# A ring of three split units, 34 raw places, roots taken by token, and second bank first in the value products

### Which function is being tuned?

```python
def rms_norm(x, g):
    xf = x.astype(jnp.float32)
    y = xf * lax.rsqrt(jnp.mean(xf * xf, axis=-1, keepdims=True) + RMS_EPS)
    return (y * g.astype(jnp.float32)).astype(x.dtype)

def swiglu(h, w_in, w_out):
    u = h @ w_in
    gate, up = u[..., :D_FF], u[..., D_FF:]
    return (jax.nn.silu(gate) * up) @ w_out

for layer in range(DEPTH):
    h = h + 0.5 * swiglu(rms_norm(h, g_ffn1[layer]), w_ffn1_in[layer], w_ffn1_out[layer])
    u = rms_norm(h, g_mix[layer])
    i = layer // 2
    if layer % 2 == 0:
        h = h + attn_mixer(u, w_attn_in[i], b_forget[i], w_attn_out[i])
    else:
        h = h + pool_mixer(u, w_pool[i], pool_scale[i])
    h = h + 0.5 * swiglu(rms_norm(h, g_ffn2[layer]), w_ffn2_in[layer], w_ffn2_out[layer])
return rms_norm(h, g_final)[:, N_META:]
```

### Which lines change?

The ring of split units shrinks from four units to three, and the room goes to four more raw places (11 from the start in place of 7, 34 in all in place of 30). Small tiles move into room that is free at their time, among them the forget gate's weights and the pad row, which are loaded later. The input comes in five transfers in place of eight, followed by the 128 columns of the identity, ahead of the first weights. In the opening the sums of squares are taken by six small matmuls with tokens on partitions, rooted and inverted as columns, and spread by six matmuls into PSUM, from which the normed tiles are made; the split of unit 3 moves behind the product of unit 0. In the value stage the small tail copy goes first, with a semaphore of its own, and each value product makes its first two blocks of the second bank before it waits for the large copy and turns to the first bank.

```diff
-RAW = 7
+RAW = 11
 FREED = 6
 MORE = 8
 KV = 9
-RING = 4
+RING = 3
...
-WARM = (9, 6)
+WARM = (11, 2)
+X_PARTS = ((0, 2), (2, 4), (4, 6), (6, 7), (7, 8))
+TOKENS = [(e * HALF + a, n) for a, n in ((0, P), (P, P)) for e in range(2)] + [(e * HALF + 2 * P, HALF - 2 * P) for e in range(2)]
...
-            for k in range(DK):
-                sp.dma_start(h[:, k, :], xT[:, k, :]).then_inc(x_landed[k], 16)
+            for i, (a, b) in enumerate(X_PARTS):
+                sp.dma_start(h[:, a:b, :], xT[:, a:b, :]).then_inc(x_landed[i], 16)
+            sp.dma_start(ident, consts_d[:, 0:P]).then_inc(ident_landed, 16)
...
+                pe.wait_ge(x_normed, DK)
                 for u in (2, 3):
...
-            column_sums(3)
+            for j, (t0, n) in enumerate(TOKENS):
+                mm = nc.tensor.matmul(psum[3][0:n, 0, j:j + 1], sumsq[:, t0:t0 + n], ones[:, 0:1], start=True, stop=True)
+            mm.then_inc(sums_done, 1)
+            pe.wait_ge(ident_landed, 16)
+            pe.wait_ge(rinv_ready, 1)
+            for j, (t0, n) in enumerate(TOKENS):
+                at = t0 % HALF
+                mm = nc.tensor.matmul(psum[2][:, t0 // HALF, at:at + n], rinv_cols[0:n, j:j + 1].to_broadcast([n, P]),
+                                      ident[0:n, 0:n], start=True, stop=True)
+            mm.then_inc(rinv_spread, 1)
             keep_warm(WARM[1])
...
                 elif i > 1:
-                    pe.wait_ge(v_ready, i)
-                for k in range(DK):
+                    pe.wait_ge(v_tail, i)
+                whi, wlo = ring_of(step_of(u))
+                for e in (1, 0):
+                    if e == 0 and i > 1:
+                        pe.wait_ge(v_ready, i)
+                    for k in range(2):
+                        blk = slice(k * P, (k + 1) * P)
+                        for w, a in ((whi, x_hi), (whi, x_lo), (wlo, x_hi)):
+                            nc.tensor.matmul(psum[2 if i == 1 else 0][:, e, 0:HALF], w[:, blk],
+                                             a[:, k, e * HALF:(e + 1) * HALF],
+                                             start=(k == 0 and w is whi and a is x_hi), stop=False)
+                for k in range(2, DK):
...
-            column_root(0, 3)
+            act.wait_ge(sums_done, 1)
+            nc.scalar.activation(root_cols[:, 0:4], psum[3][:, 0, 0:4], ACT.Sqrt, scale=1.0 / D, bias=eps_col[:, 0:1])
+            rest = TOKENS[-1][1]
+            nc.scalar.activation(root_cols[0:rest, 4:6], psum[3][0:rest, 0, 4:6], ACT.Sqrt, scale=1.0 / D,
+                                 bias=eps_col[0:rest, 0:1]).then_inc(root_ready, 1)
...
-                if k in (0, 2, 4):
+                if k in (0, 2):
                     high_steps(2 + k // 2)
+            before_result_of(1)
             combined_high(1)
...
-                nc.vector.scalar_tensor_tensor(to, h[:, k, :], gain(G_FFN1, k), rinv[:, :], ALU.mult, ALU.mult)\
+                nc.vector.scalar_tensor_tensor(two(to), two(h[:, k, :]), gain(G_FFN1, k), pair(2), ALU.mult, ALU.mult)\
...
-            column_rinv(0)
+            dve.wait_ge(root_ready, 1)
+            rest = TOKENS[-1][1]
+            nc.vector.reciprocal(rinv_cols[:, 0:4], root_cols[:, 0:4])
+            nc.vector.reciprocal(rinv_cols[0:rest, 4:6], root_cols[0:rest, 4:6]).then_inc(rinv_ready, 1)
             dve.wait_ge(gains_landed, 16)
+            dve.wait_ge(rinv_spread, 1)
...
-                if k in (1, 3, 5):
+                if k in (1, 3):
                     low_steps(2 + k // 2)
+            before_result_of(1)
             combine_x(1)
...
-                nc.vector.tensor_copy(v_of(i)[:, 0:4, :], psum[0][0:KTILE, 0, :].rearrange("p (j c) -> p j c", j=4))
-                nc.vector.tensor_copy(v_of(i)[0:kn, 4, :], psum[0][0:kn, 1, 0:P]).then_inc(v_ready, 1)
+                nc.vector.tensor_copy(v_of(i)[0:kn, 4, :], psum[0][0:kn, 1, 0:P]).then_inc(v_tail, 1)
+                nc.vector.tensor_copy(v_of(i)[:, 0:4, :], psum[0][0:KTILE, 0, :].rearrange("p (j c) -> p j c", j=4))\
+                  .then_inc(v_ready, 1)
```

More of the change, by code:

```diff
@@ L201, in trunk @@
         rinv = sb("rinv", [P, T])
-        consts = sb("consts", [P, C_COLS])
+        consts = sb("consts", [P, C_SEL])
         ones = sb("ones", [P, P])
@@ L206, in trunk @@
         eps_col = sb("eps_col", [P, 1])
-        wf = sb("wf", [P, DK * NH])
-        wf_hi = sb("wf_hi", [P, DK * NH], F32R)
-        wf_lo = sb("wf_lo", [P, DK * NH], F32R)
         bf_col = sb("bf_col", [NH, 1])
-        pad_row = sb("pad_row", [NH, T])
+        root_cols = sb("root_cols", [P, len(TOKENS)])
+        rinv_cols = sb("rinv_cols", [P, len(TOKENS)])
         stats = sb("stats", [Q, 2, 3])
@@ L214, in trunk @@
         h_tok = sb("h_tok", [Q, D])
-        o_hi = sb("o_hi", [P, O_SPLIT, Q], F32R)
-        o_lo = sb("o_lo", [P, O_SPLIT, Q], F32R)
-        o_all = sb("o_all", [P, DK, Q])
         sums = ExitStack()
@@ L222, in trunk @@
         sums.close()
+        outs = ExitStack()
+        o_all = sb("o_all", [P, DK, Q], F32, outs)
+        outs.close()
         fg, fg_l, decay = square[0:NH, 0, :], square[0:NH, 1, :], sumsq[0:NH, :]
@@ L234, in trunk @@
         probs = [sb(f"probs{i}", [Q, T], F32, mixing) for i in range(2)]
-        sb("mixing_gap", [P, T], F32, mixing)
+        o_hi = sb("o_hi", [P, O_SPLIT, Q], F32R, mixing)
+        o_lo = sb("o_lo", [P, O_SPLIT, Q], F32R, mixing)
+        sb("mixing_gap", [P, T - 2 * O_SPLIT * Q], F32, mixing)
         turned = sb("turned", [KTILE, 2 * NKT * 2 * Q], F32, mixing)
@@ L298, in trunk @@
         freed_raw = sb("freed_raw", [P, FREED, UNIT])
+        wf = sb("wf", [P, DK * NH])
+        wf_hi = sb("wf_hi", [P, DK * NH], F32R)
+        wf_lo = sb("wf_lo", [P, DK * NH], F32R)
         ident = consts[:, C_IDENT:C_IDENT + P]
@@ L308, in trunk @@
         unit_done = sem("unit_done")
-        x_landed = [sem(f"x_landed{k}") for k in range(DK)]
+        x_landed = [sem(f"x_landed{k}") for k in range(len(X_PARTS))]
+        ident_landed, rinv_spread = sem("ident_landed"), sem("rinv_spread")
         consts_landed = sem("consts_landed")
         gains_landed = sem("gains_landed")
-        fg_landed = sem("fg_landed")
+        fg_landed, pad_landed = sem("fg_landed"), sem("pad_landed")
         rows_landed = sem("rows_landed")
@@ L330, in trunk @@
         q_out, q_turned, q_ready = sem("q_out"), sem("q_turned"), sem("q_ready")
-        v_turned, v_ready = sem("v_turned"), sem("v_ready")
+        v_turned, v_tail, v_ready = sem("v_turned"), sem("v_tail"), sem("v_ready")
         stick_s_done, fox_s_done = sem("stick_s_done"), sem("fox_s_done")
@@ L372, in k_of @@
             return kv[:, m, 0:T]
+        pad_row = kv[0:NH, DK - 1, T:2 * T]
+        sel = h_tok[0:NH, 0:NH * Q]
         def v_of(m):
@@ L466, in _ @@
                 if u == 4:
-                    sp.dma_start(consts[:, :], consts_d).then_inc(consts_landed, 16)
+                    sp.dma_start(consts[:, P:C_SEL], consts_d[:, P:C_SEL]).then_inc(consts_landed, 16)
             for e in range(2):
@@ L477, in _ @@
             pool.wait_ge(consts_landed, 16)
+            pool.dma_start(bf_col[:, :], b_fg).then_inc(fg_landed, 16)
+            pool.dma_start(sel, consts_d[0:NH, C_SEL:C_COLS]).then_inc(fg_landed, 16)
+            pool.wait_ge(unit_done, K_AT - DK)
             pool.dma_start(wf[:, :], w_fg).then_inc(fg_landed, 16)
-            pool.dma_start(bf_col[:, :], b_fg).then_inc(fg_landed, 16)
-            pool.dma_start(pad_row[:, :], pad).then_inc(fg_landed, 16)
+            pool.wait_ge(unit_done, K_AT)
+            pool.dma_start(pad_row, pad).then_inc(pad_landed, 16)
             pool.wait_ge(out_done, 2)
@@ L550, in keep_warm @@
                 for _ in range(n):
-                    nc.tensor.matmul(psum[2][:, 0, :], ones[:, :], gate_s[:, 0:512], start=True, stop=True)
+                    nc.tensor.matmul(psum[1][:, 0, :], ones[:, :], gate_s[:, 0:512], start=True, stop=True)
             def group(b, l, g):
@@ L1064, in _ @@
             nc.scalar.preload_act_table_set("sqrt_and_others")
-            for k in range(DK):
-                act.wait_ge(x_landed[k], 16)
-                squares(0, k)
+            for i, (a, b) in enumerate(X_PARTS):
+                act.wait_ge(x_landed[i], 16)
+                for k in range(a, b):
+                    squares(0, k)
             act.wait_ge(set_up, 2)
             high_steps(1)
-            column_root(0, 3)
+            act.wait_ge(sums_done, 1)
[3 more added lines that the diff above has]
+                                 bias=eps_col[0:rest, 0:1]).then_inc(root_ready, 1)
             nc.scalar.preload_act_table_set("silu_and_others")
@@ L1094, in _ @@
             act.wait_ge(consts_landed, 16)
-            nc.scalar.activation(sel_r[:, :, :], consts[0:NH, C_SEL:C_SEL + NH * Q].rearrange("p (a q) -> p a q", a=NH),
+            nc.scalar.activation(sel_r[:, :, :], sel.rearrange("p (a q) -> p a q", a=NH),
```

(3 more changed lines are left out.)

### What did one profiled run look like?

How to read it: one execution, slowest core, us unless ns; L and a number is a source line. 1 busy time by engine, 2 the same in 40 slices (tenths; PEclk the granted TensorE clock), 3 DMA queues, 4 the chain that set the end, 5 groups by cost and what they waited for, 6 DMA issues and landing times.

```text
span 850.4 us, 13696 instructions; the slowest of 8 cores (847.5 to 850.4 us)
## 1 busy us (share of the span) xinstructions
PE 802.6 (94%) x5459; PEld 646.7 (76%) x5459; DVE 561.6 (66%) x788; ACT 434.3 (51%) x703; POOL 4.3 (1%) x13
## 2 busy tenths in 40 slices
PE   8889999999999999999999999999999999987675
PEld 3889999999999999999998888566665666641111
DVE  5989954599853598676447666589998999820001
ACT  4556632366641366544325444588888888710001
POOL 0000000000000000000000000000000000000000
PEclk9899999999999999999999999999999999999999
DMA  8513362133352132672227233999999999999995
GB/s 245 165 51 100 99 172 77 50 100 100 100 163 86 50 94 75 167 236 77 90 86 221 76 100 100 272 328 329 317 337 312 328 337 316 332 319 330 320 336 171
DMA packets 45309, 160.84 MB, mean 189 GB/s; under 512 B 5288, under 2 KB 5544, under 8 KB 45248
## 3 DMA queue, kind: packets, MB, share of 16 engines
q1 hardware_dynamic: 44800, 159.28, 59.8%
q0 software_dynamic: 288, 0.57, 0.2%
q10 hardware_dynamic: 160, 0.13, 0.0%
HBM read 159.70 MB, written 0.26 MB: 188 GB/s over the span
## 4 chain that ended last, share of the span: by engine, by line
PE 79%; DMA 10%; DVE 7%; ACT 2%; issue 1%; SPq 1%; DVEq 0%; ACTq 0%
PE pair L587 23%; PE pair L621 15%; PE pair L816 14%; PE pair L503 11%; PE pair L840 7%; DMA more_raw<-weights 5%; DMA kv_raw<-weights 4%; PE pair L765 2%; DVE w_lo L1288 1%; PE pair L660 1%; PE pair L921 1%; DMA raw<-weights 1%; PE pair L711 1%; ACT w_hi L982 1%; PE pair L741 1%
## 5 line engine op out<-in xcount | busy, mean ns | idle before, releaser
L982 ACT ACTIVATE w_hi<-raw 128x512 fp32r<-128x512 f32 (+2 forms) x215 | 162.0, 768 | 123.0 <-PE pair L621 69.6
L1288 DVE TENSOR_TENSOR w_lo<-raw,w_hi 128x512 fp32r<-128x512 f32 (+2 forms) x215 | 183.6, 864 | 34.2 <-ACT w_hi L982 32.1
L587 PE MATMUL pair<-xs_hi,w_hi 128*128 128x264 f32 x560 | 159.1, 284 | 2.9 <-ACT pair L1038 2.0
L587 PE MATMUL pair<-xs_lo,w_hi 128*128 128x264 f32 x560 | 159.4, 285 | 0.0
L587 PE MATMUL pair<-xs_hi,w_lo 128*128 128x264 f32 x560 | 158.7, 283 | 0.0
L587 PEld LDWEIGHTS pair<-xs_hi,w_hi 128*128 128x128 f32 x560 | 105.4, 188 | 3.5 <-DVE w_lo L1288 2.6
L587 PEld LDWEIGHTS pair<-xs_hi,w_lo 128*128 128x128 f32 x560 | 105.4, 188 | 0.0
L587 PEld LDWEIGHTS pair<-xs_lo,w_hi 128*128 128x128 f32 x560 | 105.2, 188 | 0.0
L621 PE MATMUL pair<-hid_hi,w_hi 128*128 128x264 f32 x352 | 71.7, 285 | 0.0
L621 PE MATMUL pair<-hid_lo,w_hi 128*128 128x264 f32 x352 | 71.5, 285 | 0.0
L621 PE MATMUL pair<-hid_hi,w_lo 128*128 128x264 f32 x352 | 71.2, 283 | 0.0
(11 more groups left out here) (234 smaller groups left out, 1340.2 us busy)
## 6 DMA issues: line engine op xcount, KB each, us to landing
raw<-weights SPq DMA_DIRECT2D x124, 512.0 KB, 5.8
kv_raw<-weights SPq DMA_DIRECT2D x59, 512.0 KB, 19.3
more_raw<-weights SPq DMA_DIRECT2D x55, 512.0 KB, 19.0
freed_raw<-weights SPq DMA_DIRECT2D x54, 512.0 KB, 18.6
raw<-weights SPq DMA_DIRECT2D x8, 384.0 KB, 4.9
h<-xT SPq DMA_DIRECT2D x8, 264.0 KB, 6.8
consts<-constants SPq DMA_DIRECT2D x1, 688.0 KB, 14.2
scale_row<-pool_scale POOLq DMA_DIRECT2D x2, 128.0 KB, 7.2
```

The costliest lines, as they stand in the source:

```text
L587: mm = nc.tensor.matmul(to, w[:, blk], a[:, j, k, :], start=j < 2 and k == i == 0, stop=k == DK // 2 - 1 and i == 2, skip_group_check=True)
L982: nc.scalar.activation(ring_of(step)[0][:, 0:source.shape[-1]], source, ACT.Copy).then_inc(hi_ready, 1)
L1288: nc.vector.tensor_tensor(lo[:, 0:n_cols], source, hi[:, 0:n_cols], ALU.subtract).then_inc(lo_ready, 1)
```

### What were the times without the change?

| what | before |
|---|---|
| median of 3 runs | 849.13 us (848.92 to 849.8) |
| the profiled execution's own time | 852.99 us |
| span of its slowest core, core 1 | 850.4 us |
| TensorE busy | 802.6 us (94%) |
| VectorE busy | 561.6 us (66%) |
| ScalarE busy | 434.3 us (51%) |
| DMA moved | 160.84 MB, mean 189 GB/s |
| chain that ended last | PE 79%, DMA 10%, DVE 7%, ACT 2%, issue 1% |

### What was predicted before the run?

The prediction took the weight stream to set the end, with earlier stages shifting its unbroken part one for one. Gains of 4.8 + 3.3 less 1.5, opening 0, made 6.6 us: 842.5 us, range 839.5 to 846.5.

### What happened to the run time?

Slower: a run takes 6.0% more time than it did.

The changed kernel takes 923.65 us in the median of 4 runs (898.82 to 953.84) against 849.21 us before (848.92 to 849.8, 4 runs beside them). The ratio of the other runs is 1.0599, 95% interval 1.0578 to 1.0619. So the change costs about 50 us where 6.6 us of gain were forecast. The profiled execution took 900.62 us, and its slowest core, core 1 again, spans 898.8 us against 850.4.

A forecast was written before the change was run, and what follows sets the result against it.

The forecast's parts named there:

- 1.5 us in the first FFN: First FFN: the ring of three, one split unit less ahead of TensorE, loses 1.5 us.
- VectorE's busy time as the risk of a short ring: Split FFNs: VectorE is busy 47.59 of 50 us, so a ring of three leaves little slack and TensorE will wait.
- The rival, that the shorter ring would make the kernel slower: 22 chunks: ring costs 2 us each, 44 us; last FFN bound by TensorE, about 857 us; slower by over 0.2%: 0.08.
- such waits vanish behind the stream: Split FFNs: up to some 25 us of TensorE waits vanish, as the last FFN leaves TensorE idle 10 of 50 us.
- The stream sets the end, and three units are fetched earlier: End of kernel: four more raw places less one ring unit fetch three units earlier, 4.8 us off at 1.60 us each.
- The value products, 3.3 us off: Value stage: small copy first, six matmuls into the second bank cover the large copy; 3.3 of 3.5 us waiting saved.
- The opening, 0 us: Opening: norming starts 2 us sooner, but unit 3's later split loses nearly all of it again; counted as 0.

### Why was the prediction wrong?

**The main cause.** The forecast was a gain of 6.6 us, in which the ring of split weights, cut from four units to three, cost 1.5 us in the first FFN. This is the step that failed, and the forecast gave no working for the 1.5. The first FFN lost about 60: on core 1 the first key product, which marks its end, starts at 449.19 us in place of 388.30, and everything after it shifts. With the ring back at four units and the rest of the change kept (nine raw places in place of 11), that product starts at 388.81 us; with the ring of three in the old kernel, and of the rest only the later split of unit 3 that three units force, at 444.23. So the shorter ring is the cause.

TensorE's waits there are not for split weights but for a small copy. The ring's size decides which product must be done before the next group's first weight half can be rounded, and with three units that moved from the last product of the group before to the second product of the current group. The row of roundings, subtractions and combinations that follows then no longer fits ahead of a small ScalarE copy that TensorE needs, because that copy stands behind one of the roundings in ScalarE's queue. TensorE waited 32.1 us in 17 such waits. With the copy put ahead of that rounding in ScalarE's program, the first key product starts at 414.38 us, so the order of these two steps carries 34.8 of the 60.9 us. The other 26.1 stay: a group then takes 11.73 us in place of 10.2, as it waits for the row itself.

Behind 15 of the 17 waits the next 48 matmuls took 7.6 us in place of 5.8 (in one of these stretches the granted clock was 0.54 for 3.6 us), and with 14 of the waits filled by other matmuls the delay shrank by 21.0 us. All waiting at the groups, 36.7 us against 2.9 before, and 1.8 us for each of the 15 stretches add up to 60.8 us, which accounts for the delay.

**What the forecast had looked at.** It took VectorE's busy time as the risk of a short ring, and so put the danger into the split FFNs of the later stages, where VectorE is busy for 47.59 of 50 us, and only 1.5 us into the first FFN, where TensorE had next to no gap. But busy shares do not tell how far ahead an engine must work. The first FFN has 17 group boundaries at which a chain of seven dependent steps on two engines must be over before TensorE has used up three products. VectorE's busy time there gave no sign of it: 147 of 195 us before, and only 122 after, when the two engines wait for each other (in one group VectorE 0.7 us for each rounding of the row, ScalarE 2.2 and 1.2 us for the combinations).

**The rival, that the shorter ring would make the kernel slower.** The forecast's strongest counter-case charged 2 us of waiting to each of 22 chunks of the two split FFNs and came to 857 us. Its direction was right, the stage and the time were not: a chunk there went from 8.40 to 8.64 us. With the waits around each FFN's start and end, these two FFNs take 11 us more. That such waits vanish behind the stream, as forecast, fits: what follows them takes 86.4 us in place of 108.5 (898.8 less 812.39, 850.4 less 741.89), and the last FFN, which waited 76.7 us for transfers in the chain before (20.22 + 38.25 + 18.26), waits 20.2 us after.

**The stream sets the end, and three units are fetched earlier.** The forecast counted 4.8 us off the end, for four more raw places less one unit of the ring. This held as a mechanism. The last value product ends 57.3 us later than before (590.50 against 533.22 us), the kernel 48.4 us later, so the later stages gave back 8.9 us. From that product to the end the transfers move about 98.1 MB (318 GB/s over 308.5 us), against 99.5 before (313 GB/s over 317.8 us): by this estimate two to three units fewer are left, some 4 us. The rest of the 8.9 us goes with the higher rate, and why the stream ran faster is open.

**The value products, 3.3 us off.** The waits for the copies out of PSUM were 3.5 us and are gone, and a round takes 10.2 us in place of 10.8; from the first key product to the end of the last value product it is 141.3 us in place of 144.9. But the shorter ring takes some of it back behind that: the third unit of the output projection is now split only behind the last head's softmax on VectorE, and TensorE waits 1.8 us for it.

**The opening, 0 us.** Norming starts 1.2 us sooner (19.78 against 20.94 us) and not 2 as forecast, because spreading the roots takes 2.4 us of TensorE, where 1.4 were counted for it and the small reciprocals together. The split of unit 3, which now waits for the product of unit 0, ends at 37.84 us, and the combinations of the input start then, 2.1 us later than before (35.74). So the opening lost about 2 us, most of it by the ring again: with the ring at four and the rest of the change they start at 36.19. The forecast without the ring would still have been a gain: with the ring at four and nine raw places cores 0 to 3 span 838.0 us, against 843.5 for the old kernel on the same chip.

### What carries over to other kernels?

Before a ring is made shorter, work out for each use of it which earlier step must now be done first, and look in each in-order queue for what stands behind the instruction that waits for it: here a 0.4 us copy behind a 0.6 us rounding carried 34.8 of 60.9 us of delay. A ring whose length and the loop's number of steps are close (eight half places or six, for seven steps) can change from reaching into the loop before to staying inside the same one. And a stage in which TensorE has next to no gap need not have slack; what counts is how early the other engines finish ahead of each of its needs.

### What did the runs show of the hardware?

A pause of TensorE of only 2.0 us, once in 13.9 us of otherwise unbroken matmuls, was followed by a granted clock of 0.54 for 3.6 us. It did not follow every such pause: behind one pause of 1.96 us in the changed kernel the 48 matmuls took 6.1 us and not 7.6, and in the old kernel with the ring of three some groups have 48 matmuls in 6.1 us behind the wait, and others in 7.6. With 14 matmuls of other data in the pause, all of those groups took 6.1.
